# First ten weight tiles on x without 1/rms, with 1/rms put into their outputs

## What was changed

Tiles 0 to 3 are now q, 4 and 5 k_c and v_c, 6 to 9 KV. They work on x times g without 1/rms. x arrives in two column parts, the first 256 columns ahead; it is transposed by plain transposes, a pair of 128-column blocks at a time, and split into the buffers `xqh`, `xql` that serve h later. The first weight tile is split in halves. 1/rms multiplies the outputs: as the scale of ScalarE's squares and of the copy of v, within the per-head factors of q and k, and as a row `rB` for k_c and v_c. GpSimd adds `xqh` and `xql`, multiplies by the row and, with ScalarE, leaves the normalised x in `xhi`, `xlo` for the gate matmuls, which now stand between the two compress halves, and for all tiles behind them. Constants are loaded behind the first four tiles. A few matmuls on zeros run before and between the first transposes.

```diff
-T_KC, T_VC = 0, 1
-T_KV, T_Q = 2, 6
+T_Q = 0
+T_KC, T_VC = 4, 5
+T_KV = 6
@@ sync
-            for b in range(TB):
-                sp.dma_start(h[:, b, :], x_d[b * P:(b + 1) * P, :]).then_inc(x_in[b], 16)
-            sp.dma_start(kep[:, :], kep_d).then_inc(kep_in, 16)
-            sp.dma_start(par, par_d).then_inc(small_in, 16)
-            sp.dma_start(cst, cst_d).then_inc(small_in, 16)
+            sp.dma_start(h[:, :, 0:T], xv[:, :, 0:T]).then_inc(x_first, 16)
+            load(0, wpre_d[0])
+            sp.dma_start(h[:, :, T:D], xv[:, :, T:D]).then_inc(x_rest, 16)
+            for n in range(1, RING):
                 load(n, wpre_d[n])
+            sp.dma_start(par[:, 8:NPAR], par_d[:, 8:NPAR]).then_inc(small_in, 16)
+            sp.dma_start(cst, cst_d).then_inc(small_in, 16)
+            sp.dma_start(kep[:, P:NKEP], kep_d[:, P:NKEP]).then_inc(small_in, 16)
@@ tensor
-            pe.wait_ge(kep_in, 16)
-            pe.wait_ge(S("xs_ready"), 1)
-            transpose_x()
-            tposed(T_KC, bank[0][:, 0:T], x_ready=0)
+            pe.wait_ge(ident_in, 16)
+            pe.wait_ge(x_first, 16)
+            transpose_x(0)
...
+            pe.wait_ge(S("first_lo"), 1)
+            pe.wait_ge(S("xlo_ready"), 1)
+            for b in range(TB):
+                block_rows(T_Q, 0, b, bank[4 + b][:, :])
+            pe.wait_ge(x_rest, 16)
+            for pair in range(1, 4):
+                transpose_x(pair)
+            need(T_Q)
+            pe.wait_ge(S("xlo_ready"), 2)
+            for b in range(TB):
+                m = block_rows(T_Q, 1, b, bank[4 + b][:, :])
+            m.then_inc(tile_used, 1)
+            for i in range(1, 4):
+                normal(T_Q + i, i, [bank[4][:, :], bank[5][:, :]], x_ready=2 * i + 2)
+            pe.wait_ge(small_in, 48)
+            rstd_rows(0, bank[2])
+            tposed(T_KC, bank[0][:, 0:T])
             tposed(T_VC, bank[3][:, 0:T])
             for i in range(4):
                 normal(T_KV + i, i, [bank[6][:, :], bank[7][:, :]])
...
+            pe.wait_ge(S("tok"), 1)
+            compress(0, T_W1K)
+            pe.wait_ge(S("gw_split"), 1)
+            pe.wait_ge(S("xn_lo"), KT)
+            pe.wait_ge(S("qrot"), 1)
             (gate matmuls, 24, into bank[4])
+            compress(1, T_W1V)
@@ scalar
+            act.wait_ge(tile_used, T_Q + 4)
+            act.wait_ge(S("xs_ready"), 1)
+            (squares of q, scale=st[:, 8 + b:9 + b])
+            rstd_row(0, bank[2])
+            split_hi(7)
+            rstd(2, st[:, 32:48])
+            xn_hi(0, 0)
+            split_hi(8)
+            xn_hi(1, 0)
+            split_hi(9)
+            for k in range(2, 6):
+                xn_hi(k, 0)
+            act.wait_ge(tile_used, T_KV + 4)
+            act.wait_ge(S("qrot"), 1)
+            (squares of k, scale=st[:, 8 + b:9 + b])
+            xn_hi(6, 0)
+            xn_hi(7, 0)
+            rstd(3, st[:, 16:24])
+            (copy of v, scale=st[:, 8 + b:9 + b])
+            act.wait_ge(S("xn_sum"), KT)
+            act.activation(gwh, pv("gw"), ACT.Copy).then_inc(S("gw_hi"), 1)
@@ vector
+            query_rows(0)
+            split_lo(8)
+            query_rows(1)
+            dve.wait_ge(S("qrot"), 1)
+            windows(0)
+            split_lo(9)
+            windows(1)
+            (factors and rotation of k, gwl between them)
+            split_lo(18)
+            split_lo(19)
@@ gpsimd
+            def normalised(which):
+                def xn_lo(k):
+                    pool.wait_ge(S("xn_hi"), which * KT + k + 1)
+                    pool.tensor_tensor(xlo[:, k, :], xn[which][:, k % 2, :], xhi[:, k, :].bitcast(F32),
+                                       ALU.subtract).then_inc(S("xn_lo"), 1)
+                pool.wait_ge(S("rB"), which + 1)
+                for k in range(KT):
+                    if k >= 2:
+                        pool.wait_ge(S("xn_lo"), which * KT + k - 1)
+                    x_ = xn[which][:, k % 2, :]
+                    pool.tensor_tensor(x_, xqh[k].bitcast(F32), xql[k].bitcast(F32), ALU.add).then_inc(S("xn_sum"), 1)
+                    if k:
+                        xn_lo(k - 1)
+                    pool.wait_ge(S("xn_sum"), which * KT + k + 1)
+                    pool.tensor_tensor(x_, x_, rB[which], ALU.mult).then_inc(S("xn"), 1)
+                xn_lo(KT - 1)
+            normalised(0)
```

More of the change, by code:

```diff
@@ L183, in build @@
         mrg = carve(2 * 768).rearrange("p (q c) -> p q c", q=2)
-        rB = qrot[:, 0, 0:T]
-        xn = krdup.rearrange("p b s c -> p (b s c)")[:, 0:2 * T].rearrange("p (q t) -> p q t", q=2)
+        rB = (sbt[:, 0, 0:T], qrot[:, 0, 0:T])
+        xn = [z[:, 0:2 * T].rearrange("p (q t) -> p q t", q=2)
+              for z in (pT, krdup.rearrange("p b s c -> p (b s c)"))]
+        kvc = mrg.rearrange("p q c -> p (q c)")[:, 0:2 * T].rearrange("p (w t) -> p w t", w=2)
+        warm = gates[:, 4, :]
         qst = cst[:, 0:1024].rearrange("p (q c) -> p q c", q=2)
@@ L206, in build @@
         small_in = sem("small_in")
-        x_in = [sem(f"x_in{b}") for b in range(TB)]
-        kep_in = sem("kep_in")
+        x_first, x_rest = sem("x_first"), sem("x_rest")
+        g_in = sem("g_in")
+        ident_in = sem("ident_in")
         hi_done = sem("hi_done")
@@ L264, in _ @@
         def _(sp):
-            for b in range(TB):
-                sp.dma_start(h[:, b, :], x_d[b * P:(b + 1) * P, :]).then_inc(x_in[b], 16)
-            sp.dma_start(kep[:, :], kep_d).then_inc(kep_in, 16)
-            sp.dma_start(par, par_d).then_inc(small_in, 16)
-            sp.dma_start(cst, cst_d).then_inc(small_in, 16)
             def load(slot, src):
                 sp.dma_start(raw[:, slot, :], src).then_inc(loaded[slot], 16)
-            for n in range(RING):
+            xv = x_d.rearrange("(b p) c -> p b c", p=P)
+            sp.dma_start(h[:, :, 0:T], xv[:, :, 0:T]).then_inc(x_first, 16)
+            load(0, wpre_d[0])
+            sp.dma_start(h[:, :, T:D], xv[:, :, T:D]).then_inc(x_rest, 16)
+            for n in range(1, RING):
                 load(n, wpre_d[n])
+            sp.dma_start(par[:, 8:NPAR], par_d[:, 8:NPAR]).then_inc(small_in, 16)
+            sp.dma_start(cst, cst_d).then_inc(small_in, 16)
+            sp.dma_start(kep[:, P:NKEP], kep_d[:, P:NKEP]).then_inc(small_in, 16)
             for n in range(RING, T_W1V + 4 + RING):
@@ L327, in tposed @@
                         pe.wait_ge(S("xlo_ready"), x_ready + k + 1)
-                    xh, xl = (xhi[:, k, :], xlo[:, k, :]) if n < T_WQ else (xqh[k], xql[k])
+                    xh, xl = (xhi[:, k, :], xlo[:, k, :]) if T_W1K < n < T_WQ else (xqh[k], xql[k])
                     wh, wl = hi[:, s, k * P:(k + 1) * P], lo[:, s, k * P:(k + 1) * P]
@@ L333, in tposed, with block_rows, normal, transpose_x @@
                 m.then_inc(tile_used, 1)
-            def normal(n, i, outs):
+            def block_rows(n, k, b, out):
+                s, kk = n % SPLIT, k % 2
+                wh, wl = hi[:, s, kk * 512:kk * 512 + 512], lo[:, s, kk * 512:kk * 512 + 512]
+                xh, xl = (xqh[k], xql[k]) if n < T_W1K else (xhi[:, k, :], xlo[:, k, :])
+                xh, xl = xh[:, b * P:(b + 1) * P], xl[:, b * P:(b + 1) * P]
+                pe.matmul(out, xh, wh, start=(k == 0), stop=False)
+                pe.matmul(out, xh, wl, start=False, stop=False)
+                return pe.matmul(out, xl, wh, start=False, stop=(k == KT - 1))
+            def normal(n, i, outs, x_ready=None):
                 need(n)
-                s = n % SPLIT
+                if x_ready is not None:
+                    pe.wait_ge(S("xlo_ready"), x_ready)
                 for b in range(TB):
                     for kk in range(2):
[L341 to L346, removed]
+                        m = block_rows(n, 2 * i + kk, b, outs[b])
                 m.then_inc(tile_used, 1)
-            def transpose_x():
-                for k in range(KT):
+            def transpose_x(pair):
+                for k in (2 * pair, 2 * pair + 1):
                     for b in range(TB):
[L353 to L356, removed]
+                        m = pe.transpose(bank[pair][:, (k % 2) * T + b * P:(k % 2) * T + (b + 1) * P],
+                                         h[:, b, k * P:(k + 1) * P], ident)
+                m.then_inc(S("xT_ready"), 1)
             def transpose_h():
@@ L367, in transpose_h, with rstd_rows @@
                         m.then_inc(S("xT_ready"), 1)
-            def rstd_rows():
-                pe.wait_ge(S("xs_ready"), 2)
+            def rstd_rows(which, out):
+                pe.wait_ge(S("xs_ready"), which + 1)
                 for b in range(TB):
-                    m = pe.matmul(bank[0][:, b * P:(b + 1) * P], cv_("ones"), xs[:, b, 0:P], start=True, stop=True)
+                    m = pe.matmul(out[:, b * P:(b + 1) * P], cv_("ones"), xs[:, b, 0:P], start=True, stop=True)
                 m.then_inc(S("rB_ready"), 1)
-            pe.wait_ge(kep_in, 16)
```

(208 more changed lines are left out.)

## What the kernel has to compute

```python
xn = rms_norm(x, norm1_g)          # x * rsqrt(mean(x*x) + eps) * g
proj = xn @ w_in                   # q (512), k_c, v_c, k_s, v_s, k_w, v_w (128 each), gates (24), ...
q = rope(rms_norm(q, q_norm_g), pos)
kc = rope(rms_norm(compress(k_c, cmp_pos_k, cmp_k_w1, cmp_k_w2), k_norm_g[0]), cmp_end)
vc = compress(v_c, cmp_pos_v, cmp_v_w1, cmp_v_w2)
k_s = rope(rms_norm(k_s, k_norm_g[1]), pos)
k_w = rope(rms_norm(k_w, k_norm_g[2]), pos)
g_nsa = sigmoid(g_n)
# then: three attention branches, stick-breaking attention, gates, output projection, h = x + ...
# then: out = h + PEER(rms_norm(h)), with 16384 experts read from HBM
```

## Where the time went without the edit

| | us |
|---|---|
| Time, median of 3 runs | 1114.57 (1113.87 to 1116.17) |
| Profiled execution, its own time | 1112.72 |
| Its span in the trace | 1110.8 |
| TensorE matmuls busy in the span | 1084.6 (98%) |
| VectorE busy | 889.5 (80%) |
| ScalarE busy | 696.4 (63%) |
| GpSimd busy | 295.1 (27%) |
| Granted TensorE clock, whole span | 1.0 |

### One profiled run, no edit

How to read it: one execution, slowest core, us unless ns; L and a number is a source line. 1 busy time by engine, 2 the same in 40 slices (tenths; PEclk the granted TensorE clock), 3 DMA queues, 4 the chain that set the end, 5 groups by cost and what they waited for, 6 DMA issues and landing times.

```text
span 1110.8 us, 22317 instructions
## 1 busy us (share of the span) xinstructions
PE 1084.6 (98%) x7162; PEld 972.3 (88%) x7162; DVE 889.5 (80%) x1702; ACT 696.4 (63%) x1244; POOL 295.1 (27%) x284
## 2 busy tenths in 40 slices
PE   6999999999999999999999999999999999999998
PEld 6788888799999999999999999977777777888887
DVE  5755666577999998889999999999999996444444
ACT  5345555666444444457777777799999996555443
POOL 0000222101600112653333333222222223544553
PEclk9999999999999999999999999999999999999999
DMA  7474222266445555545445444444544455555553
GB/s 258 157 231 145 73 82 89 78 193 201 161 140 187 169 185 190 184 157 163 160 153 166 153 156 165 153 151 152 161 160 151 164 172 194 189 189 195 197 192 114
DMA packets 50017, 181.34 MB, mean 163 GB/s; under 512 B 5552, under 2 KB 5680, under 8 KB 49968
## 3 DMA queue, kind: packets, MB, share of 16 engines
q1 hardware_dynamic: 49968, 180.72, 49.2%
HBM read 178.60 MB, written 2.10 MB: 163 GB/s over the span
## 4 chain that ended last, share of the span: by engine, by line
PE 71%; DVE 15%; issue 10%; ACT 1%; DMA 1%; DVEq 1%; POOL 0%; SPq 0%; POOLq 0%; ACTq 0%
PE bank L710 31%; PE bank L658 4%; DVE gsum L1493 4%; PE bank L659 4%; PE bank L660 4%; PE bank L330 4%; PE bank L331 3%; DVE lo L1363 3%; PE bank L332 3%; PE bank L672 3%; DVE big L1501 2%; PE bank L599 2%; PE bank L344 1%; PE bank L345 1%; PE bank L346 1%
## 5 line engine op out<-in xcount | busy, mean ns | idle before, releaser
L967 ACT ACTIVATE hi<-raw 128x1024 fp32r<-128x1024 f32 x253 | 268.1, 1060 | 253.9 <-PE bank L660 151.3
L1363 DVE TENSOR_TENSOR lo<-raw,hi 128x1024 fp32r<-128x1024 f32 x253 | 314.6, 1248 | 107.0 <-ACT hi L967 106.0
L658 PE MATMUL bank<-xhi,hi 128*128 128x256 f32 x1024 | 293.6, 287 | 0.8 <-DVE lo L1363 0.8
L659 PE MATMUL bank<-xlo,hi 128*128 128x256 f32 x1024 | 289.5, 283 | 0.0
L660 PE MATMUL bank<-xhi,lo 128*128 128x256 f32 x1024 | 289.4, 283 | 0.0
L1622 POOL TENSOR_TENSOR auxl<-big,auxh 128x256 fp32r<-128x256 f32 x128 | 135.1, 1056 | 258.8 <-ACT auxh L1003 258.8
L658 PEld LDWEIGHTS bank<-xhi,hi 128*128 128x128 f32 x1024 | 196.0, 191 | 2.2 <-issue 0.9
L659 PEld LDWEIGHTS bank<-xlo,hi 128*128 128x128 f32 x1024 | 196.2, 192 | 0.0
L660 PEld LDWEIGHTS bank<-xhi,lo 128*128 128x128 f32 x1024 | 195.9, 191 | 0.0
L710 PE MATMUL bank<-hi,auxh 128*128 128x512 f32 x508 | 160.7, 397 | 2.5 <-ACT hi L967 2.2
L710 PE MATMUL bank<-lo,auxh 128*128 128x512 f32 x508 | 157.3, 391 | 0.0
(11 more groups left out here) (268 smaller groups left out, 1782.5 us busy)
## 6 DMA issues: line engine op xcount, KB each, us to landing
raw<-u_d SPq DMA_DIRECT2D x128, 512.0 KB, 3.3
raw<-v_d SPq DMA_DIRECT2D x128, 512.0 KB, 3.3
raw<-wpre_d SPq DMA_DIRECT2D x78, 512.0 KB, 4.0
big<-x_d SPq DMA_DIRECT2D x2, 512.0 KB, 3.7
out_d<-big SPq DMA_DIRECT2D x2, 512.0 KB, 6.0
big<-out_d SPq DMA_DIRECT2D x2, 512.0 KB, 4.9
out_d<-big SPq DMA_DIRECT2D x4, 256.0 KB, 2.1
big<-cst_d SPq DMA_DIRECT2D x1, 719.5 KB, 7.3
```

The source lines that it names most:

```text
L658: pe.matmul(out, wh, xhi[:, k, :], start=(k == 0), stop=False)
L659: pe.matmul(out, wh, xlo[:, k, :], start=False, stop=False)
L967: act.activation(hi[:, n % SPLIT, :], raw[:, n % RING, :], ACT.Copy).then_inc(hi_done, 1)
L1363: dve.tensor_tensor(lo[:, n % SPLIT, :], raw[:, n % RING, :], hi[:, n % SPLIT, :].bitcast(F32), ALU.subtract).then_inc(lo_done, 1)
```

## A guess before measuring

TensorE was taken to set the pace where the change acts. 5.5 us gained at the front, less 2 and 1 us lost, gave 2.5 us: 1112.0 us, between 1108.5 and 1115.5, with chance 0.54 for faster by over 0.2%.

## Timing with the edit

The edit cost 0.75% of the run time.

The changed kernel took 1123.24 us, median of 4 runs (1122.87 to 1123.37), against 1114.22 us before (4 runs, 1112.86 to 1116.17). The ratio is 1.0075, 95% interval 1.0058 to 1.0093: it is slower by about 9.0 us.

What follows compares the result with a forecast made beforehand.

Steps and rivals of the forecast that it cites:

- First weight work earlier, worth 5.5 us: Front of the kernel: tile 1 starts at about 12 us, fourth Q tile ends near 20.5 instead of 26.6; 5.5 us gained.
- The low part of the last KV tile at 37.5 us, 2 us lost: VectorE, after both query rotations (5.7 us) and a window copy, delivers it at 37.5 us; TensorE wants it at 35.
- GpSimd's normalisation done at 47 to 50 us, 1 us lost: Gate matmuls wait for GpSimd's whole normalisation, started near 23 us; TensorE is through the first compress at about 47.
- The way to a slower kernel: GpSimd takes its full 28 us plus ScalarE waits; gates start near 53 us, 1117 us; chance of slower 0.16.
- The wait for tile 18 stays: Behind the compress tiles: TensorE's wait for tile 18 was to remain; no size given.
- The gain is kept to the end: Behind tile 18 TensorE is nearly full to the end, so the net 2.5 us is kept.

Runs made afterwards that it cites:

- both: The changed kernel with GpSimd's first loop on one column of each block and the two low parts ahead of the query rotations; 1115.90 us, ratio 1.0017.

## Review

### Why the prediction was wrong

The forecast was 1112.0 us, 2.5 us faster than the 1114.57 us then known; it is 1123.24 us, 9.0 us slower than the kernel before in the same comparison. The main cause is that GpSimd's new normalising loop, at 26 to 46 us, runs against VectorE when VectorE has the most to do. With each operation of that loop cut to one of its 256 columns, and all of them and their signals kept, the kernel took 1115.65 us: 7.6 of the 9.0 us.

- **"First weight work earlier, worth 5.5 us": direction right, term too large.** By its own figures it is 26.6 - 20.5 - 0.4 = 5.7 us, a small slip. The first matmul was at 8.01 instead of 15.71 us, but tile 1 started at 14.95 us, not 12, and the Q tiles ended at 23.4 us, not 20.5. The first six matmuls came 0.43 us apart instead of 0.23, and the chain that ended last runs through them, the transposes behind them and the split of tile 1. 0.43 us is the distance of half clock, but the profile gives a granted clock of 1.00 there, so why they were slow is open. At 35.1 us TensorE was 2.9 us ahead.
- **"The low part of the last KV tile at 37.5 us, 2 us lost": the step that failed.** It priced VectorE's work by rows of a stretch where GpSimd was idle, and the change itself put GpSimd's loop there. Operations with two tensors in SBUF grew from 0.69 to 1.05 us (512 columns) and from 0.42 to 0.94 (256), 16-column ones from 0.17 to 0.6. From the end of the q reductions to the last window copy VectorE needed 23.1 us; with the one-column loop, 15.9. That last low part came at 48.8 us, that of the tile before it at 40.0, and TensorE waited 3.4 and 4.8 us for them. Even without contention the last one came at 41.4 us: the Q tiles ended 2.9 us later than assumed, and the window copy ahead of it, which now has to multiply by 1/rms first, took 2.7 us where the kernel before took 1.66. The Trainium skill (GPSIMD Engine Reference, Key points) says that GpSimd shares its SBUF interfaces with VectorE and contends with instructions that have two SBUF inputs or run in a 2-port perf mode; the trace agrees: the multiply that reads PSUM beside SBUF kept its 0.69 us.
- **The same thing could be read in the kernel before.** The prediction took its normalising loop at 274 to 302 us as one that runs "beside a busy ScalarE". Some of its operations took 1.7 us instead of 0.64 to 0.74, and these overlap with VectorE's low parts, which were slowed from 1.23 us as well:

```profile
270.58 1.23 DVE L1081 TENSOR_TENSOR lo<-raw,hi 128x1024 fp32r<-128x1024 f32 x1 [1.62 <-ACT hi L746]
...
277.97 1.70 DVE L1081 TENSOR_TENSOR lo<-raw,hi 128x1024 fp32r<-128x1024 f32 x1
278.55 1.72 POOL L1583 TENSOR_TENSOR big<-big 128x256 f32<-128x256 f32 x1
```

- **The half clock behind a wait was left out.** TensorE ran tile 8 of the weights, the third of four KV tiles, at a granted clock of 0.50 and spent 5.3 us on it instead of 2.7, on tile 9, the fourth, 4.4 us, and at 114 to 117 us it had 0.52. With 22 matmuls on zeros in the two waits the kernel took 1120.10 us, 3.1 us less. This overlaps with the 7.6 us of contention, which made the waits long. The Trainium skill (TensorE: Matmul & The Clock Gate, HAM oscillation — how this bites in real kernels) describes waits between bursts of matmuls that bring the next burst back to half clock; the 0.50 behind the wait agrees. Not every wait did it: with the low parts moved ahead, one of 3.2 us was followed by full clock.
- **"GpSimd's normalisation done at 47 to 50 us, 1 us lost": wrong, and harmless.** It was done at 57.3 us, as its last two blocks stood behind the squares of the late KV tiles, but the first compress ended only at 60.5 us, so the gate matmuls did not wait. The way to a slower kernel that was named (a late GpSimd holds the gates, 1117 us) looked at the loop as something waited for, not as something that slows its neighbour.
- **"The wait for tile 18 stays": nearly.** The wait for this first weight tile behind the compress tiles shrank from 1.5 to 0.5 us: its load took 3.07 us instead of 4.20, and began at the same point, behind the fifth of the eight compress tiles.
- **"The gain is kept to the end": the path is indeed full behind this.** Of the 8.7 us lost at 71 us nothing came back, and 1.5 us of lower clock came on top in the profiled runs.

That the order of VectorE's list is not the main cause is shown: with the two low parts moved ahead of the first and of the second query rotation the kernel took 1124.20 us, and TensorE waited 7.6 us for the compress windows instead. With both costs reduced (one-column loop and the remaining wait filled with matmuls) it took 1113.13 us, ratio 0.9986 (0.9969 to 1.0003) to the kernel before. The early start by itself is therefore worth little here. VectorE now rotates q ahead of the KV low parts and windows, and is what TensorE catches up with: with the one-column loop it had hardly a pause from 28 to 44 us, and TensorE waited 3.7 us for it, or 3.6 with the low parts first. Not tried: doing the full normalisation at another time, or on another engine.

### What to carry to other kernels

An idle GpSimd is not free while VectorE is full: price each VectorE operation that has two inputs in SBUF, and each tiny one on the path, from a stretch in which GpSimd is busy, and ask what VectorE owes TensorE in just that stretch. Here the trace of the kernel before had one, at 274 to 302 us. When TensorE starts earlier, look for the engine that it will now catch up with, and allow for the next tile at half clock behind each new wait of some microseconds; matmuls on zeros in the wait are a cheap test of that part.

### What the runs showed of the hardware

- GpSimd and VectorE slow each other: VectorE's 1024-wide subtraction took 1.63 us instead of 1.23, GpSimd's 256-wide multiply 1.17 instead of 0.74. Small operations suffer most in proportion (a 16-column multiply 0.67 instead of 0.17 us); a 16-column copy with one input too (0.67 instead of 0.17); reductions of 512 columns (0.68) and operations with one operand in PSUM did not.
- The clock can fall far from the cause. All seven traces, of one execution each, have the same wait of 1.8 us for a ScalarE copy in front of the first attention scores. In the four whose clock had been at half between 39 and 57 us (the changed kernel, low parts first, one column, both) it fell again in the 6 us behind this wait, to 0.52 at 114 to 117 us in the changed kernel, and from the first scores to the second took 12.1 us. In the three whose clock had been full throughout (the kernel before and the two with filled waits) it stayed full, 10.6 us. Whether the first fall causes the second is not shown.
